# Small triangular inverses in a gated DeltaNet block: sub-blocks packed by copies around one transpose each way, decay masks added in PSUM

### What does this kernel compute?

```python
def gated_delta_chunked(q, k, v, beta, g, S0):
    ...
    G = jnp.cumsum(g.reshape(B, H, N, C), axis=-1)
    tril_incl = jnp.tril(jnp.ones((C, C), dtype=bool))
    tril_strict = jnp.tril(jnp.ones((C, C), dtype=bool), -1)
    decay_mat = jnp.exp(jnp.where(tril_incl, G[..., :, None] - G[..., None, :], -jnp.inf))
    kk = jnp.einsum('bhncd,bhnsd->bhncs', k, k)
    A = jnp.where(tril_strict, beta[..., :, None] * kk * decay_mat, 0.0)
    lhs = A + jnp.eye(C, dtype=F32)
    rhs = jnp.concatenate([v * beta[..., None], k * (beta * jnp.exp(G))[..., None]], axis=-1)
    sol = lax.linalg.triangular_solve(lhs, rhs, left_side=True, lower=True, unit_diagonal=True)
    u, w = sol[..., :DV], sol[..., DV:]
    qk = jnp.einsum('bhncd,bhnsd->bhncs', q, k) * decay_mat
    ...
```

### What was edited?

Three things. First, the exponentials: VectorE's subtract-and-clip is gone. After ScalarE has read the bare rows (where they are needed), TensorE adds a mask of 0 or -2^100 to them in PSUM (one product of a rounded identity and a 128x512 mask per step), and ScalarE takes the exponential in four calls with the negated column sum as bias. Second, `sub_blocks`: ScalarE (six quadrant copies) and VectorE (two) pack the blocks into a 128x512 tile, one full transpose turns them, a 128x256 mask is multiplied in before the inversion, one full transpose turns them back, and VectorE and ScalarE (two 32-row quadrants each, two pieces per quadrant) spread them into `tm` with a scale of 0 or 1 per partition. Third, the queues: eight preparation points of 3 gate units become four of 6 (5 for the first pair in layer 1), and the turn of direction 1 now comes ahead of TensorE's first products, that of direction 0 between them.

```diff
--- before.py
+++ after.py
@@ -58,7 +58,8 @@
 LEVELS = (16, 32, 64)
 SUB = LEVELS[0]
 QUAD = 2 * SUB
-PREP_UNITS = 3
+PREP_UNITS = ((6, 6), (5, 6))
+PACKED = 2
 NAT = (4 * QH, 2 * QH)
 N_GATE = 3 * KD
 GATE_BLOCK, BRANCH_BLOCK = N_PROJ, N_PROJ + N_GATE
@@ -68,7 +69,7 @@
 Y_EARLY = 6
 POOL_POINTS = (4, 2)
 QKV_TILES = (2, 3, 4, 5, 0, 1)
-PREP_POINTS = 8
+PREP_POINTS = 4
 SCAN_UNITS = ((1, 2, 0, 2, 0, 2, 0), (2, 3, 2, 3, 0, 3, 0))
 SCAN_POINTS = len(SCAN_UNITS[0])
 DELTA_POINTS = PREP_POINTS + 1 + SCAN_POINTS
@@ -81,7 +82,7 @@
     rest = N_GATE * KD - sum(units) - sum(LAST_UNITS) - 2 * sum(SCAN_UNITS[l])
     for w in range(2):
         n = rest * (w + 1) // 2 - rest * w // 2
-        units += [PREP_UNITS] * PREP_POINTS + [n - PREP_UNITS * PREP_POINTS] + list(SCAN_UNITS[l])
+        units += [PREP_UNITS[l][w]] * PREP_POINTS + [n - PREP_UNITS[l][w] * PREP_POINTS] + list(SCAN_UNITS[l])
     units += LAST_UNITS
     return [sum(units[:i]) for i in range(len(units) + 1)]
 
@@ -116,10 +117,11 @@
 C_SIN = C_COS + LAT
 C_MIN = C_SIN + LAT
 C_LOW = C_MIN + 2 * P
-C_HALF = C_LOW + 2 * SUB * SUB
+C_HALF = C_LOW + SUB * SUB
 N_CONST = N_KEEP + 2 * D
-assert C_HALF + 2 <= N_CONST
-NEVER = -1.0e4
+C_IDR = C_HALF + 4
+assert C_IDR + P <= N_CONST
+NEVER = -2.0 ** 100
 
 
 def build_program(nc, a):
@@ -158,6 +160,9 @@
         consts = sb("consts", [P, N_KEEP])
         with ExitStack() as s:
             c_wide = sb("c_wide", [P, 2, D], at=s)
+        with ExitStack() as s:
+            masks_r = sb("masks_r", [P, N_CONST - N_KEEP], F32R, at=s)
+        ident_r = masks_r[:, C_IDR - N_KEEP:C_IDR - N_KEEP + P]
         masks = sb("masks", [P, N_CONST - N_KEEP])
         gate_sums = nc.dram_tensor("gate_sums", (DEPTH, N_GATE, P, TOK), F32, kind="Internal")
         ones = sb("ones", [P, P])
@@ -186,8 +191,13 @@
         def half_minus(h):
             return masks[:, C_HALF - N_KEEP + h:C_HALF - N_KEEP + h + 1]
 
-        def mask_min(d):
-            return masks[:, C_MIN - N_KEEP + d * P:C_MIN - N_KEEP + (d + 1) * P]
+        def half_rows(h, r):
+            return masks[r, C_HALF - N_KEEP + 2 + h:C_HALF - N_KEEP + 3 + h]
+
+        def mask_never(d):
+
+            return masks_r[:, C_MIN - N_KEEP + d * P:C_MIN - N_KEEP + (d + 1) * P].rearrange(
+                "p (o n) -> p o n", o=1).to_broadcast([P, 4, P])
 
         def mask_level(i, d):
             return masks[:, C_LV - N_KEEP + (2 * i + d) * 64:C_LV - N_KEEP + (2 * i + d + 1) * 64]
...
@@ -255,7 +266,22 @@
 
 
         sub = xm[:, :, :].rearrange("p q n -> p (q n)")
-        sub_raw, sub_sum, sub_t = sub[:, 0:512], sub[:, 512:768], sub[:, 768:1024]
+        sub_pack, sub_sum, sub_t, sub_raw = sub[:, 0:512], sub[:, 0:256], sub[:, 256:512], sub[:, 512:1024]
+        sub_part, sub_back = sub_raw, sub_raw
+        quads = [slice(q * QUAD, (q + 1) * QUAD) for q in range(P // QUAD)]
+
+        def packed(d, q):
+
+            r = quads[q]
+            to = sub_pack[r, :].rearrange("p (i t h) -> p t h i", t=16, h=2)[:, 8 * d:8 * d + 8]
+            return to, amT[r, 8 * d:8 * d + 8, r].rearrange("p t (h i) -> p t h i", h=2)
+
+        def turned_back(q, h):
+
+            r = quads[q]
+            c = q * QUAD + h * SUB
+            return (tm[r, :, c:c + SUB], sub_back[r, :].rearrange("p (x t h) -> p t x h", t=16, h=2)[:, :, :, h],
+                    half_rows(h, r))
 
         def t_mat(d):
 
...
@@ -999,6 +1030,10 @@
                 act.activation(beta[:, :, :], ba[:, :, 0:8], ACT.Sigmoid).then_inc(bact.sem, 1)
                 act.wait_ge(s_bar, 16 * (l + 1))
                 act.activation(neg_a[:, :], ba_rows[:, 8:16], ACT.Exp).then_inc(naa.sem, 1)
+                act.wait_ge(s_mask, 16 * (l + 1))
+                act.activation(masks_r[:, C_MIN - N_KEEP:C_MIN - N_KEEP + 2 * P],
+                               masks[:, C_MIN - N_KEEP:C_MIN - N_KEEP + 2 * P], ACT.Copy)
+                act.activation(ident_r, ident, ACT.Copy).then_inc(nvr.sem, 1)
                 act.wait_ge(gab.sem, gab.at(l, 1))
                 link(act.activation(g_abs[:, :, :], gdt[:, :, :], ACT.Abs))
                 link(act.activation(g_log[:, :, :], g_abs[:, :, :], ACT.Exp, scale=-1.0))
@@ -1051,25 +1086,66 @@
                 act.wait_ge(gend.sem, gend.at(l, 1))
                 act.activation(g_end[:, :, :, :], g_end[:, :, :, :], ACT.Exp)
                 act.activation(g_state[:, :, :, :], g_state[:, :, :, :], ACT.Exp).then_inc(gendx.sem, 1)
+                def decay_up(n):
+
+                    i = n % 4
+                    act.wait_ge(row.sem, row.at(l, n + 1))
+                    if l == 0 or i % 2 == 0:
+                        act.activation(decay_rows(i), ps[:, 2 + i % 2, :].rearrange("p (q n) -> p q n", q=4),
+                                       ACT.Exp).then_inc(ega.sem, 1)
+
+                def decay_mask(n):
+
+                    w, i = divmod(n, 4)
+                    d, t0 = i // 2, 2 * (i % 2)
+                    act.wait_ge(nev.sem, nev.at(l, n + 1))
+                    if i >= 2:
+                        act.wait_ge(edn.sem, edn.at(l, n - 1))
+                    for q in range(4):
+                        col = 2 * w + q % 2
+                        last = act.activation(em[:, i % 2, q, :], ps[:, 2 + i % 2, q * P:(q + 1) * P], ACT.Exp,
+                                              bias=g_minus[:, d, t0 + q // 2, col:col + 1])
+                    last.then_inc(eax.sem, 1)
+
+                def pack(w, d):
+
+                    act.wait_ge(edn.sem, edn.at(l, 4 * w + 2 * d + 2))
+                    for q in range(PACKED * d, len(quads)):
+                        to, old = packed(d, q)
+                        last = act.activation(to, old, ACT.Copy)
+                    last.then_inc(cmp.sem, 1)
+
+                act.wait_ge(gng.sem, gng.at(l, 1))
                 for w in range(2):
-                    for i in range(4):
-                        n = 4 * w + i
-                        act.wait_ge(row.sem, row.at(l, n + 1))
-                        if l == 0 or i % 2 == 0:
-                            act.activation(decay_rows(i), ps[:, 2 + i % 2, :].rearrange("p (q n) -> p q n", q=4),
-                                           ACT.Exp).then_inc(ega.sem, 1)
-                        gates(delta_point(l, w, 2 * i))
-                        act.wait_ge(rowd.sem, rowd.at(l, n + 1))
-                        act.activation(em[:, i % 2, :, :], em[:, i % 2, :, :], ACT.Exp).then_inc(eax.sem, 1)
-                        gates(delta_point(l, w, 2 * i + 1))
+                    decay_up(4 * w)
+                    decay_up(4 * w + 1)
+                    gates(delta_point(l, w, 0))
+                    decay_mask(4 * w)
+                    decay_mask(4 * w + 1)
+                    gates(delta_point(l, w, 1))
+                    decay_up(4 * w + 2)
+                    decay_mask(4 * w + 2)
+                    gates(delta_point(l, w, 2))
+                    decay_up(4 * w + 3)
+                    decay_mask(4 * w + 3)
+                    pack(w, 0)
+                    pack(w, 1)
+                    gates(delta_point(l, w, 3))
                     late = gates_finished(l, delta_point(l, w, PREP_POINTS))
                     for g in late[:-1]:
                         gate_sum(g)
                         block(GATE_BLOCK + g + 3)
+                    act.wait_ge(zro.sem, zro.at(l, w + 1))
+                    act.wait_ge(sbt.sem, sbt.at(l, w + 1))
+                    for q in range(PACKED, len(quads)):
+                        for h in range(2):
+                            to, back, half = turned_back(q, h)
+                            last = act.activation(to, back, ACT.Copy, scale=half)
+                    last.then_inc(lowa.sem, 1)
                     for g in late[-1:]:
                         gate_sum(g)
-                    for d in range(2):
-                        act.wait_ge(tr0.sem, tr0.at(l, 2 * w + d + 1))
+                    for j, d in enumerate((1, 0)):
+                        act.wait_ge(tr0.sem, tr0.at(l, 2 * w + j + 1))
                         act.activation(um[:, 8 * d:8 * d + 8, :],
                                        ps[:, 2 + 2 * d:4 + 2 * d, :].rearrange("p b (q n) -> p (b q) n", q=4),
                                        ACT.Copy).then_inc(tr0e.sem, 1)
@@ -1543,33 +1619,34 @@
                 def sub_blocks(w):
 
 
-                    for q in range(P // QUAD):
-                        r = slice(q * QUAD, (q + 1) * QUAD)
-                        last = vec.transpose(sub_raw[r, :].rearrange("p (i t h) -> p i t h", t=16, h=2),
-                                             amT[r, :, r].rearrange("p t (h i) -> p i t h", h=2))
+                    for q in range(PACKED):
+                        to, old = packed(1, q)
+                        last = vec.tensor_copy(to, old)
                     link(last)
+                    vec.wait_ge(cmp.sem, cmp.at(l, 2 * w + 2))
+                    link(vec.transpose(sub_raw, sub_pack))
```

(133 more changed lines are left out.)

### Where does the old version spend its time?

How to read it: one execution, slowest core, us unless ns; L and a number is a source line. 1 busy time by engine, 2 the same in 40 slices (tenths; PEclk the granted TensorE clock), 3 DMA queues, 4 the chain that set the end, 5 groups by cost and what they waited for, 6 DMA issues and landing times.

```text
span 2392.1 us, 34439 instructions
## 1 busy us (share of the span) xinstructions
PE 2254.7 (94%) x12974; PEld 1900.0 (79%) x12974; DVE 1406.2 (59%) x2415; ACT 856.2 (36%) x1296; POOL 217.1 (9%) x276
## 2 busy tenths in 40 slices
PE   4999999999998989999999999999999969698998
PEld 1788878887568787888887888888899658688998
DVE  5788775724555546578885365554364663665554
ACT  2433321533441224342322253332255432245553
POOL 3010122000000000300101200000200001002001
PEclk8999999999998979999999999999999989899999
DMA  6455553422011204355554334444344120144554
GB/s 252 158 193 193 194 165 116 134 88 80 27 61 33 80 14 170 103 174 195 193 189 126 91 130 147 150 144 122 96 134 138 57 67 23 56 148 141 183 173 145
DMA packets 96452, 303.91 MB, mean 127 GB/s; under 512 B 10592, under 2 KB 17248, under 8 KB 95328
## 3 DMA queue, kind: packets, MB, share of 16 engines
q1 hardware_dynamic: 76912, 230.87, 29.9%
q0 software_dynamic: 18720, 69.21, 8.7%
q10 hardware_dynamic: 720, 2.44, 0.3%
HBM read 291.99 MB, written 10.49 MB: 126 GB/s over the span
## 4 chain that ended last, share of the span: by engine, by line
PE 55%; DVE 5%; ACT 2%; issue 1%; DMA 0%; ACTq 0%; SPq 0%; DVEq 0%
PE ps L1852 16%; PE ps L1854 16%; PE ps L1853 15%; PE ps L2197 1%; DVE w_lo L1298 1%; PE ps L2221 1%; PE ps L2103 1%; PE ps L2124 1%; PE ps L2228 0%; PE ps L2282 0%; PE ps L2280 0%; PE ps L2112 0%; PE ps L2040 0%; DVE tm L1571 0%; DVE xm L1548 0%
## 5 line engine op out<-in xcount | busy, mean ns | idle before, releaser
L1852 PE MATMUL ps<-h_hi,w_hi 128*128 128x512 f32 (+1 forms) x2176 | 777.6, 357 | 25.5 <-DVE h_lo L1206 9.7
L1854 PE MATMUL ps<-h_hi,w_lo 128*128 128x512 f32 (+1 forms) x2176 | 760.1, 349 | 0.0
L1853 PE MATMUL ps<-h_lo,w_hi 128*128 128x512 f32 (+1 forms) x2176 | 759.7, 349 | 0.0
L1298 DVE TENSOR_TENSOR w_lo<-raw,w_hi 128x1024 fp32r<-128x1024 f32 (+2 forms) x416 | 474.7, 1144 | 464.3 <-ACT w_hi L728 460.5
L728 ACT ACTIVATE w_hi<-raw 128x1024 fp32r<-128x1024 f32 (+2 forms) x416 | 404.4, 974 | 624.9 <-DMA raw<-in_w_down 315.8
L1852 PEld LDWEIGHTS ps<-h_hi,w_hi 128*128 128x128 f32 x2176 | 417.4, 192 | 115.5 <-issue 42.6
L1854 PEld LDWEIGHTS ps<-h_hi,w_lo 128*128 128x128 f32 x2176 | 417.5, 192 | 51.7
L1853 PEld LDWEIGHTS ps<-h_lo,w_hi 128*128 128x128 f32 x2176 | 418.0, 192 | 48.4
L1852 PE MATMUL ps<-a_hi,w_hi 128*128 128x512 f32 (+1 forms) x1050 | 363.4, 346 | 9.1 <-DVE buf_b L1747 3.3
L1854 PE MATMUL ps<-a_hi,w_lo 128*128 128x512 f32 (+1 forms) x1050 | 360.1, 343 | 0.0
L1853 PE MATMUL ps<-a_lo,w_hi 128*128 128x512 f32 (+1 forms) x1050 | 358.9, 342 | 0.0
(11 more groups left out here) (252 smaller groups left out, 1950.3 us busy)
## 6 DMA issues: line engine op xcount, KB each, us to landing
raw<-in_w_up SPq DMA_DIRECT2D x176, 512.0 KB, 3.9
ada<-in_w_ada_t POOLq DMA_DIRECT2D x128, 512.0 KB, 3.8
raw<-in_w_down SPq DMA_DIRECT2D x64, 384.0 KB, 3.2
raw<-in_w_gate SPq DMA_DIRECT2D x48, 512.0 KB, 3.7
raw<-in_w_down SPq DMA_DIRECT2D x64, 320.0 KB, 2.9
raw<-in_w_proj SPq DMA_DIRECT2D x32, 512.0 KB, 3.4
raw<-in_w_merge SPq DMA_DIRECT2D x16, 512.0 KB, 4.0
raw<-in_w_out SPq DMA_DIRECT2D x16, 512.0 KB, 3.5
```

The source lines that it names most:

```text
L1298: vec.tensor_tensor(w_lo[:, j % RING, 0:cols], raw[:, j, 0:cols], w_hi[:, j % RING, 0:cols].bitcast(F32), ALU.subtract).then_inc(s_lo, 1)
L1852: pe.matmul(out, wh, rows_hi[:, i, c], start=first, stop=False)
L1853: pe.matmul(out, wh, rows_lo[:, i, c], start=False, stop=False)
L1854: return pe.matmul(out, wl, rows_hi[:, i, c], start=False, stop=last)
```

### How long did it take before?

| | |
|---|---|
| time, median of 3 | 2398.9 us (2393.9 to 2401.73) |
| the profiled execution's own time | 2394.06 us |
| its span | 2392.1 us |
| TensorE matmul busy | 2254.7 us (94%) |
| TensorE weight load busy | 1900.0 us (79%) |
| VectorE busy | 1406.2 us (59%) |
| ScalarE busy | 856.2 us (36%) |
| mean granted TensorE clock | 0.971 of full |

### What was expected?

VectorE's chain up to `tm` was taken to set the time where TensorE, the bound, waits. Gains of 5.5 us per pair, less what later packing gives back, were summed to about 9 to 10 us: 2389 us, range 2376 to 2399.

### Faster or slower?

Run time stayed within half a per cent, down by 0.27%.

| | before | after |
|---|---|---|
| time, median of 20 | 2401.47 us (2392.85 to 2407.23) | 2394.64 us (2387.48 to 2402.7) |
| ratio, with its 95% interval | | 0.9973 (0.9963 to 0.9984) |
| profiled execution, its time and span | 2394.06, 2392.1 us | 2392.37, 2390.7 us |
| VectorE busy | 1406.2 us | 1369.3 us |
| ScalarE busy | 856.2 us | 891.5 us |

The changed kernel is 0.27% faster, about 6.4 us. Single executions of either kernel spread over 14 to 15 us, more than the gain, and the two profiled ones are only 1.4 us apart; so the ratio is taken for the size, and the traces for where time goes.

The account below looks back on a forecast made before the run.

Parts of the forecast that it names:

- What bounds the stage: Where TensorE runs out of side work, VectorE's chain up to `tm` sets the time; TensorE's four waits total 46.9 us.
- The chain itself: VectorE's work up to `tm`, per pair: 9.4 us removed, 5.0 us added, a gain of 4.4 us.
- the spread by ScalarE: Last step into `tm`: ScalarE's four pieces decide, at 0.4 us each, 1.7 us in all.
- A full transpose in: In the chain up to `tm`: one transpose each way, put at 1.05 us each, as cost goes with the 512 elements.
- Chain and turns together: Up to `tm` and right behind it: 5.5 us gained per pair, 22 us in four.
- the turns: Behind `tm`: turning the second half first, its copy beside products, takes away the 1.1 us wait per pair.
- What is given back: Ahead of the chain: packing starts some 5.5 us later per pair in layer 0, 1.5 to 2 us in layer 1.
- The sum: Whole kernel: about 9 to 10 us gained, 2389 us; faster by over 0.3% was given 0.62.
- The way to a slower kernel: Late masks and the subtraction held behind ScalarE's packing cost 7 us or more per pair: 2407 us; slower, chance 0.09.

### Why was the prediction right in sum, and which term was off?

**The main cause.** The kernel became 0.27% faster (2401.47 to 2394.64 us, ratio 0.9973). The new way through the 16x16 blocks saves time on the path, and the new way to make the decay masks, with its order of the queues, gives most of it back. With the sub-blocks and turns changed alone, and the decays as before, the kernel took 2376.88 us against 2398.75 (ratio 0.9898, 24.5 us less); the whole change is 6.4 us less by its ratio. From the first decay rows of a pair to the first use of `tm`, summed over four pairs, it is 161.6 us before, 147.5 with sub-blocks and turns alone, and 164.7 with everything: the decay part costs 17.1 us there, and the two ratios are 18 us apart. Most of that is order and not form: with the order of ScalarE's queue and the place of the last masks mended, the same masks and exponentials took 151.2 us.

**What bounds the stage** was said to be VectorE's chain up to `tm` (from packing the 16x16 blocks to their inverses in `tm`), for which TensorE waited 46.9 us. Right: each time that chain ended earlier, TensorE's first use of `tm` moved with it.

**The chain itself** was put at 9.4 us removed and 5.0 added, 4.4 gained. From the first packing to the first use of `tm` it took 18.13 us before (718.69 to 736.82) and 14.39 after (724.24 to 738.63): 3.7 us gained in the pairs of layer 0, 3.6 in those of layer 1. The term that was mis-sized is the spread by ScalarE, put at 0.4 us a piece by its copy of 128x256 out of PSUM (0.38 us). The four pieces took 0.71 us each, so the spread cost 2.7 us and not 1.7. A full transpose in took 0.71 us instead of the 1.05 assumed, which paid for a third of that. The pieces have no more elements per partition than that copy, but read every 32nd word; they also read SBUF and not PSUM, and take a scale for each partition. The Trainium skill ("SBUF — State Buffer", Specifications) says that SBUF is read in lines of 16 bytes and that each crossing to a new line costs time; the 0.71 us against 0.38 are in line with it. But VectorE's pieces, with the same stride, took 0.42 us, and no run here changed the layout alone, so the cause of the 0.71 us is not shown.

**Chain and turns together** were put at 22 us in four pairs (the turns, now made one ahead of the first products and one between them, at 1.1 us a pair). The kernel with only those two parts gained 24.5 us (19 to 30 by its interval). The size came out, but the trace counts less: 14.0 us up to `tm` and, by the turns, about 1 us a pair. Compared at the same mean granted clock (0.970 to 0.972) that kernel was 14 to 19 us faster, from one to seven executions each; the rest goes with its higher clock (median 0.972 against 0.969 in the same round). The turns alone measured 0.9989 (0.9972 to 1.0006), so their 1.1 us per pair can't be confirmed by the ratio, though at the same mean clock that kernel was 5 to 8 us faster.

**What is given back** was put at 5.5 us of later packing in each pair of layer 0 and 1.5 to 2 us in layer 1, for two reasons: the last mask comes behind all 24 gate units, and ScalarE packs before it rounds the next weights. Measured against the first decay rows, packing began 6.8 and 6.5 us later in layer 0, and 0.5 and 4.0 us later in layer 1. So the delay was put too small in layer 0 and in one pair of layer 1, and too large by 1 to 1.5 us in the other. Both reasons hold. With ScalarE packing direction 0 earlier and its gate block before direction 1, the way to `tm` fell by 10.3 us in four pairs; with the last masks after 18 units too, and ScalarE's queue ordered to suit, by 3.1 us more, and that kernel took 0.9925 of the time before. Another 3.7 us to the kernel with the old decays remain, where VectorE waits 4.95 us for masked rows that come late and together, and then has 5.8 us of work in one piece. That this is what they are made of is read from the trace; no run changed the form of the decays alone, nor the 20 or 24 units ahead of the wait.

**The sum** was said to be 9 to 10 us, 2389 us; the ratio says 6.4 us (3.8 to 8.9). The sum doesn't follow from its own terms: nothing in layer 0, and 5.5 us less the 1.5 to 2 given back in each pair of layer 1, are 7 to 8 us. The highest chance, 0.62, was put on more than 0.3% faster; the 0.27% (0.16 to 0.37) lies in the band that was given 0.29. The mis-sized spread and the later start of packing (1.0 to 1.3 us more per pair than put in layer 0) go the way of the miss. The trace's own count is smaller than the measured gain: 3.1 us lost up to `tm`, and about 1 us per pair won by the turns, so 1 us, as the two profiled executions are 1.4 us apart.

What lies between goes with the clock. Each execution's mean granted clock is on record, for 20 executions of the changed kernel (median 0.970) and, from later rounds, for 45 of the kernel before (median 0.968). The time follows it: the kernel before took 2408.8 us at 0.963 and 2390.5 at 0.972. At 0.970, where each has seven executions, the medians are 2397.1 us before and 2394.6 after, 2.5 us apart (0 to 3.4 at four other values). So some 2 to 3 of the 6.4 us stand at the same clock; the other 4 came with a higher clock, which the prediction did not count. That the forecast came so near is in this part luck. Why the changed kernel's clock was higher is not shown, and this is a comparison and not an experiment.

**The clock was left out of the prediction.** In the kernel before and in the changed one, the granted clock fell to 0.50 in each of the four waits for `tm` or right behind it. In all kernels with these waits as they are, the products behind took 35.5 to 37.0 us (once 33.9) or 41.3 to 41.9 us, according to when it came back and whether it fell again; with the waits of the changed kernel filled by products of no use they took 32.26 us each time, and the kernel took 2380.15 us (0.9926 of the time before, 0.9905 to 0.9948). The Trainium skill ("TensorE: Matmul & The Clock Gate", HAM oscillation) describes such a fall: a matmul engine that waits for data between groups of products starts each group at the lower clock. The trace agrees, with 10.5 us of waiting and the products behind it at 0.50; that this lasted 20 us is the trace's own number. Two ways that are 6 us apart, in each of four stages, would also be enough for the 15 us over which single times spread.

**The way to a slower kernel** (the late masks and the held subtraction cost 7 us or more in every pair) came about in layer 0, with 6.8 and 6.5 us, and there the way to `tm` is indeed 3 us longer than before. Layer 1 did not follow, with 0.5 and 4.0 us; that its gate units are half as long was the prediction's reason, and no run varied them.

### What carries over to other kernels?

When a change shortens a chain and also reorders the queues that feed it, time the start of the chain and its length apart: here the length fell by 3.6 to 3.7 us in every pair and the start moved back by up to 6.8. Where the granted clock varies between executions, compare executions with the same mean clock as well: a quarter of a per cent can be the clock's. Before giving a helper engine new pieces, look at what already stands behind them in its queue: 4 us of packing ahead of one weight conversion held the very engine that it was to relieve. Price a strided copy by a strided copy, not by a contiguous one of the same size.

### What was not expected of the hardware?

- TensorE stayed at 0.50 of its clock for up to 20 us of products that left it no idle time, after a wait of 10.5 us. In the kernel before with its long waits filled, a wait of 1.16 us for the copies to `um` was followed by a fall to 0.50 in three pairs and by none in the fourth; in the changed kernel with filled waits, one of 3.07 us was not followed by any.
- Products of no use in a wait made the changed kernel faster: 17.8 us less than before against 6.4 without them.
- A transpose of 128x512 took 0.71 us from packed columns and 1.03 us from a broadcast and strided source; one of 32x512 had taken 1.07 and 1.03.
- ScalarE's exponential of 128x512 in one call takes 0.63 us; as four calls with a bias of their own it takes 1.14 us, end to end.
